# Banded attention in groups of 512 score columns, with fixed banks in the projections and an early logarithm

**Trace summary.** How to read it: one execution, slowest core, us unless ns; L and a number is a source line. 1 busy time by engine, 2 the same in 40 slices (tenths; PEclk the granted TensorE clock), 3 DMA queues, 4 the chain that set the end, 5 groups by cost and what they waited for, 6 DMA issues and landing times.

```text
span 3963.4 us, 67405 instructions; the slowest of 8 cores (3930.1 to 3963.4 us)
## 1 busy us (share of the span) xinstructions
PE 3672.5 (93%) x23251; PEld 1988.0 (50%) x23251; DVE 1783.3 (45%) x3252; ACT 2093.0 (53%) x3186; POOL 171.1 (4%) x250
## 2 busy tenths in 40 slices
PE   7768998889999999999999999999999999999998
PEld 3434534444455545555456454564545655455653
DVE  3265442554445543454433544425444254533353
ACT  4252542735457344854449454494544964449833
POOL 0010001000010000100000000000000000000000
PEclk9889999999999999999999999999999999999999
DMA  9846998378971888337861466402464024551043
GB/s 170 148 88 118 169 184 180 73 143 174 225 170 45 181 200 205 92 79 190 213 205 41 113 164 219 145 25 96 142 205 146 19 71 160 178 170 35 27 143 122
DMA packets 106471, 542.35 MB, mean 137 GB/s; under 512 B 10784, under 2 KB 12064, under 8 KB 70176
## 3 DMA queue, kind: packets, MB, share of 16 engines
q1 hardware_dynamic: 62688, 341.97, 25.8%
q0 software_dynamic: 26208, 163.03, 25.4%
q10 hardware_dynamic: 17248, 33.03, 2.6%
HBM read 630.76 MB, written 70.25 MB: 177 GB/s over the span
## 4 chain that ended last, share of the span: by engine, by line
PE 79%; ACT 6%; DMA 6%; issue 4%; DVE 4%; ACTq 0%; DVEq 0%; SPq 0%; POOL 0%; POOLq 0%
PE psall L764 26%; PE psall L783 14%; PE psall L914 6%; PE psall L898 5%; PE psall L1065 4%; PE psall L941 3%; PE psall L1080 3%; DMA wring<-wall 3%; PE psall L832 3%; PE psall L1093 3%; PE psall L745 2%; DMA outT<-U 2%; ACT ftmp L1165 2%; ACT ftmp L1167 1%; PE psall L860 1%
## 5 line engine op out<-in xcount | busy, mean ns | idle before, releaser
L764 PE MATMUL psall<-hT,wring 128*128 128x512 bf16 x5248 | 1143.7, 380 | 22.2 <-DVE U L1518 12.3
L764 PEld LDWEIGHTS psall<-hT,wring 128*128 128x128 bf16 x5248 | 513.9, 98 | 647.2 <-issue 34.4
L783 PE MATMUL psall<-U,wring 128*128 128x512 bf16 (+1 forms) x3344 | 627.0, 347 | 17.4 <-DMA wring<-wall 16.7
L1513 DVE TENSOR_TENSOR ftmp<-ftmp,psall 128x512 f32<-128x512 f32 x352 | 242.1, 688 | 622.1 <-ACT ftmp L1259 622.1
L783 PEld LDWEIGHTS psall<-U,wring 128*128 128x128 bf16 x3344 | 327.7, 98 | 297.9 <-issue 23.1
L1254 ACT ACTIVATE ftmp<-psall 128x512 f32<-128x512 f32 x352 | 210.2, 597 | 467.6 <-PE psall L764 418.1
L914 PE MATMUL psall<-qz,akT 128*128 128x512 bf16 (+3 forms) x1152 | 329.9, 362 | 17.3 <-DVE U L1563 9.4
L1329 ACT ACTIVATE U<-psall 128x1024 bf16<-128x1024 f32 (+3 forms) x322 | 291.9, 951 | 30.7 <-PE psall L914 20.2
L1205 ACT ACTIVATE U<-x_sb 128x512 bf16<-128x512 f32 x104 | 65.6, 630 | 408.8 <-DVE x_sb L1527 392.4
L1518 DVE TENSOR_TENSOR U<-ftmp,psall 128x512 bf16<-128x512 f32 x352 | 242.0, 687 | 75.8 <-DMA outT<-U 37.8
L1257 ACT ACTIVATE ftmp<-ftmp,sm 128x512 f32<-128x512 f32 x352 | 254.4, 723 | 34.1 <-ACT ftmp L1254 1.5
(11 more groups left out here) (162 smaller groups left out, 4282.9 us busy)
## 6 DMA issues: line engine op xcount, KB each, us to landing
wring<-scr SPq DMA_DIRECT2D x159, 1024.0 KB, 6.4
wring<-wall POOLq DMA_DIRECT2D x91, 1024.0 KB, 13.5
wring<-scr SPq DMA_DIRECT2D x78, 704.0 KB, 4.8
wring<-scr SPq DMA_DIRECT2D x57, 768.0 KB, 4.3
wring<-wall POOLq DMA_DIRECT2D x50, 704.0 KB, 9.8
scr<-wring SPq DMA_DIRECT2D x31, 1024.0 KB, 12.3
wring<-wall POOLq DMA_DIRECT2D x39, 768.0 KB, 7.7
outT<-U ACTq DMA_DIRECT2D x28, 512.0 KB, 8.5
```

What stands on the lines that cost most here:

```text
L764: mm = e.matmul(ps[b][:, :], Wv(i, ((2 * (fc % 2) + part) * 8 + kc) * 128, 128), hT[:, kc, :], start=(kc == 0), stop=(kc == 7))
L783: mm = e.matmul(ps[b][:, cols], Wv(i, fc * 128, 128), hid(fc)[:, cols], start=(fc == 0), stop=(fc == NFC - 1))
L1513: e.tensor_tensor(out=sg, in0=sg, in1=bank_of(kg)[:, :], op=ALU.mult).then_inc(*release(kg))
```

**Old kernel.**

| | before |
|---|---|
| time, median of 3 runs | 3960.13 us |
| profiled execution's own time | 3965.14 us |
| its span, slowest of 8 cores | 3963.4 us (3930.1 to 3963.4) |
| mean granted TensorE clock, by core | 0.979 to 0.983 |
| TensorE matmuls | 3672.5 us busy, 93%, 23251 instructions |
| ScalarE | 2093.0 us busy, 53%, 3186 instructions |
| VectorE | 1783.3 us busy, 45%, 3252 instructions |
| chain that ended last | PE 79%, ACT 6%, DMA 6%, issue 4%, DVE 4% |

**Task.**

```python
for l in range(DEPTH):
    x = x + 0.5 * swiglu(rmsnorm(x, ffn1_norm[l]), ffn1_wg[l], ffn1_wu[l], ffn1_wd[l])
    h = rmsnorm(x, mix_norm[l])
    aq, ak, av, bq, bk, bv, cq = jnp.split(h @ w_in[l], [...], axis=-1)
    # q and k are normalised per head; aq and ak are rotated as well
    o_a = diff_attention(aq, ak, av, lam, lambda_init, a_sub_norm[l])   # block-causal, 4 heads
    o_b = chunk_band_attention(bq, bk, bv, b_rel_bias[l])               # 8 heads of 64
    o_c = memory_attention(cq, mk, mv)                                  # 256 memory tokens
    gates = jax.nn.sigmoid(h @ w_gate[l] + b_gate[l])
    y = einsum(branches, w_branch[l], gates);  x = x + y @ w_out[l]
    x = x + 0.5 * swiglu(rmsnorm(x, ffn2_norm[l]), ffn2_wg[l], ffn2_wu[l], ffn2_wd[l])
    x = rmsnorm(x, final_norm[l])

def chunk_band_attention(q, k, v, rel_table):      # CHUNK = 64, band of 9 chunks
    sc = jnp.einsum('bcqhd,bckhd->bchqk', qc, kb) * scale + rel_table[:, rel]
    p = jax.nn.softmax(jnp.where(valid, sc, NEG), axis=-1)
    return jnp.einsum('bchqk,bckhd->bcqhd', p, vb)
```

**Modification.** Attention B's items are put together so that their columns add up to 512: with the eight key blocks of a tile numbered 0 to 7, the groups are (0, 2), (1, 6), (3), (4), (5, 7), and in the first tile (4), (5, 7), (6). A group has one bank pair, one exponential and one slot of the ring, so there are 20 steps in a tile instead of 32 (12 instead of 16 in the first); the matmuls and VectorE's operations stay one set for each block. TensorE lags by two groups instead of three items. The tails are stepped fewer times, and the last head's tail on VectorE loses one yield. In the projections the products rotate over banks 3, 4, 0, 1, the statistics over 2, 7 and the rotations over 5, 6. ScalarE takes one logarithm of a constant after the gates' last tanh.

```diff
@@ -320,17 +320,6 @@
-class Around(Rotation):
-    kept = None
-    def take(self):
-        b = super().take()
-        return super().take() if b == self.kept else b
 class Side(Rotation):
@@ -424,7 +413,7 @@
     lamv = ftmp[:, 1, 0:256]
-    ERING, BRING, BLAG = 7, 5, 3
+    ERING, BRING, BLAG = 7, 5, 2
@@ -485,16 +474,16 @@
-        nb = 4 * len(b_blocks(t))
-        per = nb // 4
+        per = len(b_groups(t))
+        nb = 4 * per
         plan = [0] * nb
...
         rest = [s for s in range(nb) if s not in turns]
-        for k in range(32):
-            plan[rest[k * len(rest) // 32]] += 1
-        return plan + [3, 3, 3] + [6, 8, 8, 8, 6, 4]
+        for k in range(35):
+            plan[rest[k * len(rest) // 35]] += 1
+        return plan + [3, 3] + [6, 8, 8, 8, 6, 4]
@@ -605,8 +594,20 @@
+    def b_groups(t):
+        j0, out = 4 * t - 4, []
+        for members in ((4,), (5, 7), (6,)) if t == 0 else ((0, 2), (1, 6), (3,), (4,), (5, 7)):
+            at_col, group = 0, []
+            for m in members:
+                group.append((j0 + m, at_col))
+                qlo, qhi, _, _ = b_cols(t, j0 + m)
+                at_col += (qhi - qlo + 1) * 128
+            out.append((group, at_col))
+        return out
     def b_order(t):
-        return [(cc, j) for cc in range(4) for j in b_blocks(t)]
+        return [(cc, g) for cc in range(4) for g in range(len(b_groups(t)))]
@@ -804,10 +805,9 @@
                              start=(kc == 0), stop=(kc == 7), skip_group_check=True)
-            nb.kept = b
         def projections(t):
-            nb = Around((3, 7, 0, 1, 2, 5, 6, 4))
+            nb, stat, turned = Rotation((3, 4, 0, 1)), Rotation((2, 7)), Rotation((5, 6))
             slot = {}
@@ -837,19 +837,16 @@
                     key = ("rt", t, step - 3)
-                    q.wait_ge(*vacant(key, b := nb.take()))
+                    q.wait_ge(*vacant(key, b := turned.take()))
                     q.wait_ge(*released(("pj", t, step - 3)))
...
                     key = ("hs", t, step - 1)
-                    q.wait_ge(*vacant(key, b := nb.take()))
+                    q.wait_ge(*vacant(key, b := stat.take()))
                     q.wait_ge(*at("hsq", t, step - 1))
-                    if JOBS[step - 1] == BY_HALVES[-1]:
-                        nb.kept = None
                     e.matmul(ps[b][:, :], C(JOB_CM[JOBS[step - 1][0]]), sqh[:, FM.index(step - 1) % 2, :],
                              start=True, stop=True).then_inc(*filled(key))
-            assert b == 2
@@ -866,7 +863,7 @@
         def a_tail(t, h, nb):
-            for _ in range(11):
+            for _ in range(11 if h < 3 else 10):
                 yield
@@ -954,7 +951,7 @@
         def b_tail(t, cc, side):
-            for _ in range(10):
+            for _ in range(7):
                 yield
@@ -965,48 +962,54 @@
+            per = len(b_groups(t))
             def weighted(n):
-                cc, j = order[n]
-                qlo, qhi, _, _ = b_cols(t, j)
-                bo = 0
-                if j == order[0][1]:
-                    q.wait_ge(*vacant(("bO", t, cc), bo))
-                    q.wait_ge(*beside(("bO", t, cc), bo + 1))
+                cc, g = order[n]
+                group, _ = b_groups(t)[g]
+                if g == 0:
+                    q.wait_ge(*vacant(("bO", t, cc), 0))
+                    q.wait_ge(*beside(("bO", t, cc), 1))
                 q.wait_ge(*released(("pj", t, JOB["bv", 3])))
-                q.wait_ge(*at("bE", t, cc, j))
+                q.wait_ge(*at("bE", t, cc, g))
                 for half in range(2):
-                    for qb in range(qlo, qhi + 1):
-                        o = (qb - 4 * t) * 65
-                        mm = e.matmul(ps[bo + half][:, o:o + 65], b_exp(n)[:, half, (qb - qlo) * 128:(qb - qlo) * 128 + 128],
-                                      bvc[:, j % 8, 2 * cc + half, 0:65], start=(j == order[0][1] and qb == qlo),
-                                      stop=(j == order[-1][1]), skip_group_check=True)
-                mm.then_inc(*sig("bpv", t, cc, j))
-            for n, (cc, j) in enumerate(order):
-                _, _, c0, c1 = b_cols(t, j)
-                key = ("bS", t, cc, j)
+                    for j, col in group:
+                        qlo, qhi, _, _ = b_cols(t, j)
+                        for qb in range(qlo, qhi + 1):
+                            o, c = (qb - 4 * t) * 65, col + (qb - qlo) * 128
+                            mm = e.matmul(ps[half][:, o:o + 65], b_exp(n)[:, half, c:c + 128],
+                                          bvc[:, j % 8, 2 * cc + half, 0:65],
+                                          start=(g == 0 and j == group[0][0] and qb == qlo),
+                                          stop=(g == per - 1), skip_group_check=True)
+                mm.then_inc(*sig("bpv", t, cc, g))
+            for n, (cc, g) in enumerate(order):
+                group, _ = b_groups(t)[g]
+                key = ("bS", t, cc, g)
                 q.wait_ge(*at("padded", t, 4 + cc))
...
                 q.wait_ge(*beside(key, b + 1))
-                for part in range(2):
-                    mm = e.matmul(ps[b + part][:, 0:c1 - c0], bkT[:, cc, (j % 8) * 128:(j % 8 + 1) * 128],
-                                  padded(4 + cc, part)[:, c0:c1], start=True, stop=True)
+                for j, col in group:
+                    _, _, c0, c1 = b_cols(t, j)
+                    for part in range(2):
+                        mm = e.matmul(ps[b + part][:, col:col + c1 - c0], bkT[:, cc, (j % 8) * 128:(j % 8 + 1) * 128],
+                                      padded(4 + cc, part)[:, c0:c1], start=True, stop=True, skip_group_check=True)
                 mm.then_inc(*filled(key))
...
                 tick(tails)
-                if cc == 1 and j == order[-1][1]:
+                if cc == 1 and g == per - 1:
                     while last:
...
                     weighted(n - BLAG)
-                if j == order[-1][1]:
-                    g = b_tail(t, cc, side)
-                    next(g)
-                    tails.append(g)
+                if g == per - 1:
+                    tail = b_tail(t, cc, side)
+                    next(tail)
+                    tails.append(tail)
             for n in range(len(order) - BLAG, len(order)):
@@ -1357,24 +1360,24 @@
             order = b_order(t)
-            for n, (cc, j) in enumerate(order):
-                _, _, c0, c1 = b_cols(t, j)
-                key = ("bS", t, cc, j)
+            for n, (cc, g) in enumerate(order):
+                group, cols = b_groups(t)[g]
+                key = ("bS", t, cc, g)
                 if n >= BRING:
                     q.wait_ge(*at("bpv", t, *order[n - BRING]))
-                q.wait_ge(*full(("bS", t, cc, j)))
+                q.wait_ge(*full(key))
                 b = V.bank[key][0]
-                e.activation(out=b_exp(n)[:, :, 0:c1 - c0], in_=psall[:, b:b + 2, 0:c1 - c0], func=AF.Exp,
+                e.activation(out=b_exp(n)[:, :, 0:cols], in_=psall[:, b:b + 2, 0:cols], func=AF.Exp,
                              scale=0.125).then_inc(*release(key))
                 tick(last)
-                if cc == 1 and j == order[-1][1]:
+                if cc == 1 and g == len(b_groups(t)) - 1:
                     while last:
...
         def attention_c(t, due):
-            first = 4 * len(b_blocks(t)) + BLAG
+            first = 4 * len(b_groups(t)) + BLAG
             for c in due(first - 1):
@@ -1393,6 +1396,7 @@
                 gate(t, c)
+            e.activation(out=sm[:, 12:13], in_=one_ap, func=AF.Ln)
             for dc, hf in WO_GROUPS:
@@ -1456,8 +1460,7 @@
             if s >= 2:
-                j = (4 * t + 3) if s < 6 else b_blocks(t)[-1]
-                q.wait_ge(*full(("aS", t, s - 2, j) if s < 6 else ("bS", t, s - 6, j)))
+                q.wait_ge(*full(("aS", t, s - 2, 4 * t + 3) if s < 6 else ("bS", t, s - 6, len(b_groups(t)) - 1)))
             elif t == 0:
@@ -1598,8 +1601,6 @@
                             op0=ALU.mult).then_inc(*sig("olam", t, h))
-            if h == 3:
-                yield
             q.wait_ge(*at("olam", t, h))
@@ -1653,11 +1654,11 @@
         def b_tail(t, cc):
-            for _ in range(4):
+            for _ in range(2):
                 yield
...
             bo = V.bank[key][0]
-            q.wait_ge(*at("bpv", t, cc, 4 * t + 3))
+            q.wait_ge(*at("bpv", t, cc, len(b_groups(t)) - 1))
             pair = psall[:, bo:bo + 2, 0:260].rearrange("p h (a c) -> p h a c", c=65)
@@ -1684,34 +1685,38 @@
             q.wait_ge(*at("btexp"))
-            for n, (cc, j) in enumerate(order):
-                qlo, qhi, c0, c1 = b_cols(t, j)
+            per = len(b_groups(t))
+            for n, (cc, g) in enumerate(order):
+                group, _ = b_groups(t)[g]
                 E = b_exp(n)
-                near, c2 = 128 * b_near(j, qlo, qhi), (qhi - qlo) * 128
-                q.wait_ge(*released(("bS", t, cc, j)))
```

(29 more changed lines are left out.)

**Predicted.** The prediction took TensorE, busy 93% of the span, to bound the kernel. Gains of 34 us at the start of banded attention, 8 us in the projections and 3 us for the table load sum to 45 us, giving 3915 us, range 3885 to 3955 us.

**After the run.** The edit hardly moved the run time (-0.4%).

The changed kernel takes 3944.16 us (median of 7 executions), the kernel before 3967.03 us (median of 7, in the same measurements). In some executions of either kernel the cores of one die or of both have a lower granted clock than in the rest and the time is longer, so the ratio here, and every mean further down, is taken over the executions (or the cores) without it. The ratio is 0.996, with a 95% interval of 0.9947 to 0.9973: about 16 us faster, where 45 us were forecast.

A forecast was written before the change was run, and what follows sets the result against it.

The forecast's parts named there:

- Projections: Projections: the statistics matmul waits 20.6 us for squares and 11.4 us for a bank; banks of its own should give 8 us.
- The logarithm: Table load ahead of the logarithm, 8 x 1.28 us: loaded early it may give 3 us, as later matmuls mostly cover it.
- Banded attention: Start of banded attention: about 18 of 22.5 us, 6 of 37.1 us and half of 8 x 2.5 us, together 34 us.
- 10 us were forecast: Slow stretch after the holes in banded attention: some 2.5 us lost per tile to the lower clock, half of 8 x 2.5 won.
- only idle time and clock could be won: Whole kernel: the change leaves the matmuls as they are, so it can only win idle time and time at the lower clock.
- ScalarE's 23.2 us before the logarithm: Start of banded attention: ScalarE stands 23.2 us waiting for VectorE's sum of squares, about 3 us in each of 8 tiles.
- the 3.21 us hole: TensorE's hole before a banded score, taken to be one of ScalarE's waits for VectorE's sum of squares.
- the 37.1 us before attention A's turned outputs: Start of banded attention: TensorE's wait for the first attention's turned output, part of it the last head's; 6 us to be won.
- The strongest way to end slower: Banded attention: weighted products wait for exponential and mask, 0.5 us for 20 groups in 8 tiles, 80 us, giving 3995 us.

**Why the prediction was right in part and wrong in size.**

The forecast was 3915 us from 3960.13 us, 45 us faster. The measured ratio is 0.996, about 16 us. The direction was right, within 2% was right, and 3944.16 us lies in the range of 3885 to 3955 us, but the size is a third of the forecast. The main cause of the outcome: the gain is that of the early logarithm (without it alone, 4.7 us of 16.9 us are left, mean of four cores against the kernel before), and the new projection banks lose 13.1 us in their stage, so that the 10.3 us of the grouped banded attention are spent on them. By stages, in the mean of the 8 cores, banded attention came out 24 us short of its term, the projections 21 us short, the logarithm 14 us over, and the stages that the prediction put at nothing gave 3 us.

- **Projections, 8 us of gain expected, 13.1 us of loss measured.** This is the step that failed outright. The prediction counted the waits that banks of their own would take from the statistics (33.1 us, now 5.0 us, so that part held) and did not ask how soon each product comes back to a bank. Four banks for the products, three of them taken at once by the halved products, put 49.1 us of waits before the products. With the old banks put back alone, the stage went from 454.6 to 441.2 us, and the kernel stood 25.8 us under the one before instead of 16.9 us; attention A behind it gave 7 us of that back.
- **The logarithm, 3 us expected, 12 to 17 us measured.** The mechanism was named, its price was wrong: the step said that the matmuls after the load mostly cover it. The statistics follow the squares by only two groups, so they do not. Idle time before the statistics fell from 26.8 to 16.1 us in the mean of the cores, 1.3 us in each of 8 tiles, which is the whole load of 1.28 us; and the most that the lower clock can have cost in the stage (half of the time at the lower level) fell from 12.4 to 5.8 us. With the logarithm alone taken out of the changed kernel the stage rose by 14.3 us and the whole by 12.2 us.
- **Banded attention, 34 us expected, 10.3 us measured.** The waits for exponentials fell by as much as forecast (the score's idle time from 25.2 to 9.0 us). But the step took each wait's time as won. The idle time of TensorE in the stage was 54.9 us before (scores 25.4, gate matmuls 14.2, last head's output 11.8, others 3.5) and is 56.0 us after (7.8, 11.7, 11.9 and 24.6): the waits changed their names. So none of the 10.3 us is idle time. TensorE's busy time in the stage fell from 240.8 to 229.2 us. Half of what it spent at the lower clock level, 21.7 us before and 16.1 us after, is what that level cost: 5.6 us won, where 10 us were forecast. The other 6 us are shorter busy time at the same clock, though the prediction said that only idle time and clock could be won. One source of them shows in the trace: the weighted products now go in runs of eight of 242 ns at the full clock, where runs of two, four, six and eight took 109, 125, 183 and 243 ns; by these medians the grouping saves about 0.1 us for each pair of heads, some 3 us in all (an estimate).
- **The waits at the start of banded attention were read too large.** The prediction put ScalarE's 23.2 us before the logarithm at about 3 us in each of 8 tiles. The trace has 13.8 us of them in three waits for the first three heads of attention A, all in the first tile; before the last head's logarithm it is 1.2 to 1.8 us in a tile. And the 3.21 us hole came only in part from that wait (1.56 us): the table load and the tanh behind the logarithm, 1.88 us, stood in it too, and the change did not take these away. Of the 37.1 us before attention A's turned outputs, only 11.8 us are the last head's, 7.7 us of them in the first tile; so in the seven other tiles there were 4 to 5 us to win where 6 us were put down, and none were won.
- **What the step did not see: the order of tanh and logarithm.** Twenty wide steps instead of 32 narrow ones with two gate matmuls in each complete the first gate in step 3 instead of step 6, so ScalarE goes tanh, logarithm, tanh and loads 14 tables more, 18 us of its time. With the first tanh held back alone, the stage fell from 285.2 to 276.0 us and the whole by 7.7 us. But with the loads removed in another way, by spreading the first gate's matmuls, the stage stayed at 283.7 us. So it is shown that the order of the first tanh and the logarithm costs 8 to 9 us; that the loads alone are the reason, and not also the tanh that moved with them, is not shown. What then limits the stage stays open. The waits that are left name VectorE, which has the last head's output to normalise and right behind it the first banded output to copy out of a bank that the last head needs (12.8 us of waits in seven tiles with the tanh held back, 14.6 us with the matmuls spread); no run here shortened that work or gave it another bank.
- **The strongest way to end slower, 80 us for the lag of two groups, did not come.** The weighted products wait for a mask or exponential for 0.8 us in all in the changed kernel, as in the one before (0.9 us).

With the old banks put back and the first tanh held back, both in one kernel, it stood 33.8 us under the one before, the two costs adding up (8.9 and 7.7 us alone). Even so it is short of 45 us.

**What to carry to other kernels.**

When a shared rotation of banks is split, write down for each job which earlier job had its bank, how many steps back, and what that job must still pass; the wait taken from one kind can come back larger before the other. Where a schedule packs more filler into fewer steps, check the order of everything on the side engine that needs a different table, not only the counts. A wait's time is won only if nothing else ends just behind it: before it is put into a sum, look for the next thing that the same stretch waits for. And a group's idle time is a sum over the whole run: see in which tiles it lies before it is divided by their number.

**What the runs showed of the hardware.**

- A load of an activation table stopped ScalarE for its own 1.28 us and no more: from the last square to the logarithm ScalarE stood 1.11 us and then loaded for 1.28 us in the kernel before, and stood 1.13 us with the load moved away. The Trainium skill, page "ScalarE: Activation LUTs", section "What ACT_TABLE_LOAD costs", gives about 1283 ns for the load and about 1380 ns more for a drain. The load agrees; the drain is not seen here (in the changed kernel an exponential ended at 2669.72 us, the load began at 2669.75 us, the tanh at 2671.04 us).
- The clock moves a stage by itself. The projections of two kernels that have the same code there took 455.6 and 450.3 us (means of 8 cores, one trace each, on one chip), with 11.3 and 6.2 us for half of the time at the lower level. Putting the old banks back took the low clock out of the projections (10.2 to 0 us by the same measure, cores 0 to 3) and added 6.6 us of it to attention A right behind. A stage gain under 5 us should not be believed from one trace.
